# A modulation row multiplied inside the expert loop, a fused tail, constants loaded ahead, and stores from SyncE

### Which function is being tuned?

```python
def hier_moe(h, ...):          # 512 tokens of 1024, 32 experts, every token goes to two of them
    ...                        # weight (n_tok, 2), expert (n_tok, 2)
    def expert_block(args):
        xblk, e = args
        a = jax.nn.silu(xblk @ w_gate[e]) * (xblk @ w_up[e])
        return a @ w_down[e]
    yb = lax.map(expert_block, (xb, block_expert)).reshape(cap, d)
    return segment_sum(yb * buf_w[:, None], buf_tok, ...)      # two weighted rows per token

xl = xl + mod_l[5] * hier_moe(hl, *moe_w)    # mod_l[5]: one row of 1024, the same for all tokens
return rmsnorm(xl, g_final)                  # (1, 512, 1024)
```

### Which lines change?

Five things are changed. The row `mod_out` is multiplied into each block's result in the expert loop, by one more VectorE instruction on 64x1024 with a semaphore of its own, for which ScalarE's store now waits. In the tail the four VectorE instructions of a token tile become two. The two constant rows are loaded ahead of the loop, as soon as GpSimd's splits are done. VectorE waits for these rows before the loop and not after it. The four stores to the output are issued by SyncE.

```diff
@@ SyncE, after the expert loads
+            for i in range(NC_LAT):
+                sp.wait_ge(fin_ok, i + 1)
+                sp.dma_start(out[0][P * i:P * i + P, :], yg[2 * i]).then_inc(out_done, 16)
+            sp.wait_ge(out_done, 16 * NC_LAT)
@@ GpSimd
             pool.wait_ge(mod_out_s, 16)
-
-            pool.wait_ge(blocks_done, 1)
-            pool.wait_ge(idx_ok, 1)
+            pool.wait_ge(split_ok, 8)
             pool.dma_start(mod_out, mod_scr.partition_broadcast(P)).then_inc(mod_in_s, 16)
             pool.dma_start(g_last, g_final.partition_broadcast(P)).then_inc(mod_in_s, 16)
+            pool.wait_ge(idx_ok, 1)
+            pool.wait_ge(blocks_done, 1)
             ...
-            for i in range(NC_LAT):
-                pool.wait_ge(fin_ok, i + 1)
-                pool.dma_start(out[0][P * i:P * i + P, :], yg[2 * i]).then_inc(out_done, 16)
-            pool.wait_ge(out_done, 16 * NC_LAT)
@@ ScalarE, end of a block
                         for half in range(2):
                             A(y_low[0:BS, 512 * half:512 * half + 512], bank[3 + half][BS:2 * BS, :], ACT.Copy).then_inc(y_lo, 1)
-                        act.wait_ge(y_ok2, blk * 2 + 4)
+                        act.wait_ge(y_scaled, blk + 1)
                         act.dma_start(y_scr[blk], y_sb[0:BS, :]).then_inc(y_out, 16)
@@ VectorE
+            dve.wait_ge(mod_in_s, 32)
             with dve.Fori(0, NE // 2, 1) as ep:
                 ...
                             v.tensor_tensor(y_sb[0:BS, 512 * half:512 * half + 512], bank[3 + half][0:BS, :],
                                             y_low[0:BS, 512 * half:512 * half + 512], ALU.add).then_inc(y_ok2, 1)
+                        dve.wait_ge(y_ok2, blk * 2 + 4)
+                        v.tensor_tensor(y_sb[0:BS, :], y_sb[0:BS, :], mod_out[0:BS, :], ALU.mult).then_inc(y_scaled, 1)
             ...
-            dve.wait_ge(mod_in_s, 32)
             for i in range(NC_LAT):
                 dve.wait_ge(yg_in[i], 32)
                 a, b = yg[2 * i], yg[2 * i + 1]
-                link(v.tensor_scalar(a, a, wtok[0][:, i:i + 1], None, ALU.mult))
-                link(v.scalar_tensor_tensor(a, b, wtok[1][:, i:i + 1], a, ALU.mult, ALU.add))
-                link(v.tensor_tensor(a, a, mod_out, ALU.mult))
-                v.tensor_tensor(a, a, xltok[:, i, :], ALU.add).then_inc(fin_ok_pre, 1)
+                link(v.scalar_tensor_tensor(a, a, wtok[0][:, i:i + 1], xltok[:, i, :], ALU.mult, ALU.add))
+                v.scalar_tensor_tensor(a, b, wtok[1][:, i:i + 1], a, ALU.mult, ALU.add).then_inc(fin_ok_pre, 1)
```

More of the change, by code:

```diff
@@ L415, in build @@
             sem("aT_ok"), sem("y_ok2"), sem("y_out"))
-        fin_ok_pre = sem("fin_ok_pre")
+        fin_ok_pre, y_scaled = sem("fin_ok_pre"), sem("y_scaled")
         mod_out_s, mod_in_s, yg_in, fin_ok = (
```

### What does the profiler show before the change?

The page is one execution under the profiler, slowest core; times in us unless marked ns, Lnnn a source line. Parts: engine busy times, 40 slices in busy tenths (PEclk is TensorE's granted clock), DMA queues, the critical chain, the costliest instruction groups (busy, mean ns, idle before and its releaser), DMA issues.

```text
span 1768.9 us, 25056 instructions
## 1 busy us (share of the span) xinstructions
PE 1563.8 (88%) x9881; PEld 1047.6 (59%) x9882; DVE 860.5 (49%) x1270; ACT 412.9 (23%) x815; POOL 471.3 (27%) x314
## 2 busy tenths in 40 slices
PE   4999998959999998879699999864999999999990
PEld 2688445648788785555578778743444444444440
DVE  2898303573446675437736945335333333323335
ACT  2422104313002124631200110024222222222221
POOL 2332201143643314334545555503000000000002
PEclk9999999979999998889889999986999999999995
DMA  9212512001221213338023412550899999999964
GB/s 324 89 48 95 143 48 84 12 1 48 95 96 56 89 48 143 143 118 310 1 95 119 143 48 96 194 143 1 343 430 429 428 430 428 428 431 428 428 256 172
DMA packets 66941, 329.95 MB, mean 187 GB/s; under 512 B 3868, under 2 KB 4236, under 8 KB 53824
## 3 DMA queue, kind: packets, MB, share of 16 engines
q1 hardware_dynamic: 58320, 292.56, 41.9%
q0 software_dynamic: 5504, 27.76, 4.5%
q10 hardware_dynamic: 3056, 8.79, 1.3%
HBM read 311.98 MB, written 17.13 MB: 186 GB/s over the span
## 4 chain that ended last, share of the span: by engine, by line
PE 70%; DVE 12%; DMA 9%; ACT 4%; issue 2%; SPq 1%; ACTq 1%; POOL 0%; DVEq 0%; POOLq 0%
PE bank L871 33%; PE bank L1194 9%; DMA arena<-in_w_exp_up_dram 6%; PE bank L1211 5%; PE bank L915 5%; PE bank L1172 4%; PE bank L947 3%; PE bank L1019 3%; PE bank L934 2%; DMA arena<-in_w_ada_dram 2%; PE bank L1201 1%; DVE arena L1924 1%; ACT arena L1408 1%; DVE w_high L1530 1%; DMA arena<-in_w_in_dram 1%
## 5 line engine op out<-in xcount | busy, mean ns | idle before, releaser
L563 POOL TENSOR_TENSOR ring_low<-arena,w_high 128x1024 fp32r<-128x1024 f32 x104 | 263.1, 2534 | 329.5 <-DVE w_high L1530 329.5
L1194 PE MATMUL bank<-arena 128*64 128x512 f32 x1056 | 233.9, 593 | 6.4 <-DMA arena<-in_w_exp_up_dram 5.4
L871 PE MATMUL bank<-hT_low,w_high 128*128 128x512 f32 x576 | 227.2, 394 | 0.0
L1530 DVE CAST w_high<-arena 128x1024 fp32r<-128x1024 f32 x104 | 98.5, 953 | 189.4 <-PE bank L871 133.4
L1194 PEld LDWEIGHTS bank<-arena 128*64 128x64 f32 x1056 | 75.1, 137 | 159.0 <-issue 145.5
L871 PE MATMUL bank<-h_high,w_high 128*128 128x512 f32 x384 | 151.9, 396 | 0.6 <-DVE arena L1755 0.6
L871 PE MATMUL bank<-h_high,ring_low 128*128 128x512 f32 x384 | 150.3, 391 | 0.0
L1643 DVE SCALAR_TENSOR_TENSOR arena<-arena,vec 128x512 f32<-128x512 f32 (+1 forms) x156 | 133.5, 856 | 5.5
L748 POOL DMA_DIRECT2D arena<-mod_scr x1 | 0.6, 563 | 499.1 <-ACT ms L1507 499.1
L1172 PEld LDWEIGHTS bank<-arena 128*128 128x128 bf16 x3264 | 104.3, 99 | 40.3 <-issue 40.3
L871 PEld LDWEIGHTS bank<-hT_low,w_high 128*128 128x128 f32 x576 | 110.2, 191 | 22.6 <-issue 0.2
(11 more groups left out here) (397 smaller groups left out, 2597.9 us busy)
## 6 DMA issues: line engine op xcount, KB each, us to landing
arena<-in_w_exp_gate_dram SPq DMA_DIRECT2D x32, 2048.0 KB, 16.6
arena<-in_w_exp_up_dram SPq DMA_DIRECT2D x32, 2048.0 KB, 19.6
arena<-in_w_exp_down_dram SPq DMA_DIRECT2D x32, 2048.0 KB, 17.9
arena<-in_w_in_dram SPq DMA_DIRECT2D x22, 2048.0 KB, 7.7
arena<-in_w_ada_dram SPq DMA_DIRECT2D x12, 2048.0 KB, 8.6
arena<-in_w_branch_dram SPq DMA_DIRECT2D x6, 2048.0 KB, 7.9
y_scr<-arena ACTq DMA_DIRECT2D x33, 256.0 KB, 7.7
arena<-a_scr POOLq DMA_DIRECT2D x4, 2048.0 KB, 9.0
```

Of the source, the lines that this page charges most:

```text
L563: g.tensor_tensor(raw_tile(u, ring_low), raw_tile(u), w_high[u % NHI].bitcast(f32), ALU.subtract).then_inc(w_lo, 1)
L871: ins = mm(bk(gi)[:, 0:n_tok], a[:, k, :], b, start=k + j == 0, stop=(k, j) == (KT - 1, 2))
L1194: ins = mm(bank[1 + j][at:at + BS, :], xg[:, k, :], w[:, k, :], start=k < 2, stop=k >= KT - 2)
L1530: v.tensor_copy(w_high[u % NHI], raw_tile(u)).then_inc(w_hi, 1)
```

### How long did it take before?

| what | us |
|---|---|
| median of three runs (lowest, highest) | 1772.09 (1771.64, 1774.39) |
| the profiled execution's own time | 1770.64 |
| its span | 1768.9 |
| TensorE busy | 1563.8 (88%) |
| VectorE busy | 860.5 (49%) |
| ScalarE busy | 412.9 (23%) |
| GpSimd busy | 471.3 (27%) |
| last result store issued by ScalarE, end of the loop | 1724.18 |
| last store to the output issued | 1760.92 |

### Faster or slower?

New time over old: 1.0159, so slower.

| what | before | after |
|---|---|---|
| median, us | 1771.87 | 1799.24 |
| lowest to highest, us (4 runs each) | 1771.31 to 1774.39 | 1794.06 to 1809.33 |
| ratio, with its 95% interval | | 1.0159 [1.0113, 1.0204] |
| span of the profiled execution | 1768.9 | 1796.9 |
| first to last gate copy of the expert loop (line 1493, 32 transitions) | 468.5 | 508.9 |

The change makes the kernel 27 us slower; the interval goes from 20 to 36 us. In the two traces the loop's 32 transitions grow by 40.4 us and the last block by 1.2 us, and the tail shrinks by 13.8 us. With 0.2 us from ahead of the loop that is the 28.0 us between the two spans.

What follows compares the result with a forecast made beforehand. The prediction took TensorE as nearly always busy in the expert loop, with ScalarE's chain almost as long; the loop's +34 us less the tail's 10 us gave +24 us, taken a little lower: 1794 us, range 1781 to 1805.

Steps and rivals of the forecast that it cites:

- loss in the expert loop: Expert loop: 38 us of slips plus 1.3 us behind the last block, less 5.4 us of weight waits, net +34 us.
- gain in the tail: Tail: earlier gathers about 2 us, less VectorE work 7.6 us, stores from SyncE perhaps 0.5 us; 10 us in all.
- The slip per block: Expert loop: the multiply delays about half of 32 block transitions by 1.3 us, the others by 1.1 us; 38 us.
- The 1.1 us: Slip of 16 transitions where ScalarE waits for TensorE, since the timeline shows the product done 0.1 us ahead.
- The waits for expert weights: Expert loop: TensorE's 5.4 us of waits for expert weights are covered by the slower pace.
- The step of the loop that failed: Expert loop: net +34 us, from slips of 38 us, 1.3 us behind the last block and 5.4 us of covered waits.
- The tail's arithmetic: Tail: each of four tiles loses multiplies of 0.7 and 1.22 us, 7.6 us in all, as VectorE sets the pace.
- The earlier gathers: Tail: gathers start 1.4 us earlier without two constant rows ahead, and share no transfers with them; about 2 us together.
- The stores from SyncE: Tail's end: issuing the output stores from SyncE gives perhaps 0.5 us.
- The early loads of the rows: Ahead of the expert loop: loading the constant rows early costs nothing lasting.
- strongest way to the other side: Expert loop: slack in ScalarE's register loads before the gate copy absorbs the multiply, only the tail counts, 1762 us; faster 0.07.

### Why was the prediction right on the whole, and which of its terms missed?

The forecast was 1794 us with a range of 1781 to 1805, and the kernel takes 1799.24 us. It was built from a loss in the expert loop (+34 us) and a gain in the tail (-10 us). Both signs were right and both sizes too small: +41.6 us with the last block, and -13.8 us.

**The main cause** is where the multiply stands. It sits between a block's last addition and the store that ScalarE issues, and ScalarE reaches the next block's gate copy only after that store and the register loads of the loop, 2.0 or 2.4 us later in most blocks. From the gate copy run the addition, the Silus and the product for which TensorE waits. TensorE's waits for this product rose from 1.2 to 39.2 us. With the same number of VectorE multiplies, made on other data, and the store no longer waiting for them, the kernel took 1759.67 us and these waits were 0.6 us; with no multiply at all it took 1760.63 us. Both kernels leave the modulation out of the output. So about 39 us hang on the place of the multiply in ScalarE's order, and nothing measurable on VectorE's time for it.

**The slip per block** was forecast as 1.3 us in the transitions where ScalarE was bound by issue and 1.1 us in the others, 38 us in all. The waits rose by 38.0 us, but that they agree so well is partly luck. Of the 32 waits eight were 0.8 to 0.9 us, seventeen 1.1 to 1.5 us, six 1.55 to 2.66 us, where the stretch from store to gate copy was 2.7 to 3.8 us, and one was none; sixteen of 1.24 us and sixteen of 0.83 us would be 33 us. The 1.1 us rested on a product that was done 0.1 us ahead of its matmuls. In those blocks of the kernel before, the gate copy had itself waited for TensorE's gate matmuls, so ScalarE had more slack than that, some 0.4 us by the waits of 0.83 us.

**The waits for expert weights**, 5.4 us before, were forecast to vanish behind the slower pace, and are 0. The median time from issue to landing of the up weights fell from 19.6 to 12.9 us. When the multiply was taken off the path, 6.3 us of them came back. The same 50 us in the later part of the loop, before and then after (last three numbers: granted clock, DMA share, GB/s), show what stood behind them:

```profile
1600.00:1650.00 50.00, 49.48 (x537) 25.26 (x535) 15.16 (x30) 11.91 (x24) 0.00 (x0) 1.00 1.01 429
```

```profile
1600.00:1650.00 50.00, 47.37 (x476) 24.01 (x474) 18.28 (x32) 11.48 (x22) 0.00 (x0) 0.97 0.78 315
```

Over its 32 transitions the kernel before moved 421 GB/s at a DMA share of 0.99, with TensorE busy for 462.0 of 468.5 us. The weights of 32 experts are 201 MB; at 429 GB/s I estimate 469 us for them. So the loads had as little room as TensorE and ScalarE, and with the multiply off the path the loop fell back to about that length, 468.2 to 469.0 us. In the kernel after, the 32 transitions moved 387 GB/s and the loads paused as in the second row: they no longer set the pace.

**The step of the loop that failed** is that only waits were counted, and nothing was put down for matmuls that run slower behind them. 38.0 - 5.4 gives 32.6 us, and the 32 transitions grew by 40.4 us. Most of the other 7.8 us is TensorE's clock. At 1.2 GHz instead of 2.4 GHz it ran for some 3 us in each of four blocks, behind waits of 1.55 to 1.82 us for the product. The stretches of the kernel after around one of them (the third number from the right is the granted clock):

```profile
1641.00:1643.50 2.50, 0.72 (x25) 0.60 (x21) 1.14 (x2) 1.64 (x3) 0.00 (x0) 1.00 1.00 426
1643.50:1645.00 1.50, 1.46 (x13) 1.46 (x14) 0.01 (x1) 0.00 (x0) 0.00 (x0) 0.73 1.00 426
1645.00:1647.40 2.40, 2.40 (x48) 2.35 (x45) 0.41 (x1) 0.00 (x0) 0.00 (x0) 0.50 1.02 437
```

```profile
1643.54 1.41 PE L1201 MATMUL bank<-arena 128*128 128x64 f32 x8 [1.82 <-DVE arena L2069]
1644.74 2.77 PE L1172 MATMUL bank<-arena 128*128 128x64 bf16 x48
```

The 48 gather matmuls take 2.77 us; at the full clock, in most blocks, they take 1.57 us. Such a transition takes 17.1 to 17.5 us and not 15.3 or 15.7, so I estimate some 1.5 us for each, 6 us in all; about 2 us I leave unexplained. The Trainium skill, TensorE: Matmul & The Clock Gate (Part 1: The HAM clock gate), says that the clock has these two levels and that activity decides between them. By that rule, the trace agrees: it shows 1.00 and 0.50, and the falls come where TensorE had idled longest but for two cases, told below.

**The tail's arithmetic** was forecast as 7.6 us, from one product of 1.22 us and one scaling of 0.7 us less in each of four tiles, with VectorE setting the pace. From the first VectorE instruction on gathered rows to the end of the last normalisation the trace lost 7.64 us. The scaling had taken 0.74 to 0.91 us in the trace before.

**The earlier gathers** were forecast as 2 us and gave 0.94. The two loads that stood ahead of them had taken 1.4 us to issue, but with them gone GpSimd still needed 1.48 us from the end of the loop to its first gather, against 2.14 us before. So the gathers started 0.7 us earlier, and not 1.4.

**The stores from SyncE** were forecast as 0.5 us, for issue and landing, and that step failed most: the end of the kernel came 5.2 us sooner. Landing is indeed only a little faster, 2.6 us against 2.9. The Trainium skill, DMA: Bandwidth & Descriptors (Specifications), puts the first byte at about 1 us for a DMA of GpSimd and 0.6 us for one of SyncE. That difference of 0.4 us is near the 0.3 us between these landings, and is not the 5.2 us. The rest lies behind the last byte. With only the stores moved to SyncE in the kernel before, the stretch behind the last normalisation went from 8.28 to 3.08 us and the time from 1771.71 to 1764.95 us.

**The early loads of the rows** were forecast to cost nothing lasting. With no multiply, and the loads and their wait in place, the 32 transitions took 468.2 us, as long as in the kernel before.

The forecast's strongest way to the other side, 1762 us with the multiply absorbed, names the time that the kernel has if the multiply is off the path (1759.67 us). It didn't come about, because the register loads follow the store in ScalarE's own order and had little or no slack in front of the gate copy. The two sums that missed, by +7.6 us in the loop and by -3.8 us in the tail, partly cancelled, so that 1794 us lies as near to 1799.24 us as it does is partly luck.

### What carries over to other kernels?

Before work is moved into a loop because an engine has room there, ask who waits for its result, and what that engine's own sequencer does next in order: here VectorE was busy for 152 of 468.5 us and had room for 40 us of products, but ScalarE stood behind each of them and took the next block's first instruction with it. A distance of the kind "store, then 2.0 to 2.4 us of nothing but issue, then the next instruction" is occupied time. The parts of a change should be priced one by one: here the tail and the stores gained 12 us, and one multiply in the wrong place lost 39. A kernel that keeps the multiply and has another engine issue the block's store was not tried.

### What did the runs show of the hardware that was not expected?

**TensorE's clock can fall behind a single short wait, and doesn't always.** In the kernel after TensorE was busy for 471 of the 508.9 us of the loop's transitions. Its waits of 0.81 to 1.46 us left the clock at 2.4 GHz; behind four waits (1.55, 1.65, 1.77 and 1.82 us) it fell to 1.2 GHz for some 3 us. One wait of 1.64 us and one of 2.66 us had no fall behind them, so the wait's length alone doesn't decide. With the multiply made twice the waits were 2.0 to 3.0 us, but for one of 0.93 us, and 16 of the 32 transitions took 18 to 20 us, where 16.5 to 17.0 us is the usual length at full clock.

**A kernel whose last transfers are issued by GpSimd ended later.** In the kernel before nothing moved any more for the last 5 us of the span; in the kernel after it was about 1 us, and likewise in the kernel before with only its stores moved to SyncE. The DMA share and the GB/s in 40 slices of the last part, first of the kernel before (1758 to 1769 us), then of the kernel after (1786 to 1797 us):

```profile
DMA  0000000039999349989200000000000000000000
GB/s 0 0 0 0 0 0 0 0 149 432 372 432 402 119 194 387 447 372 417 90 0 0 0 0 0 0 0 0 0 0 0 0 0 0 0 0 0 0 0 0
```

```profile
DMA  9910000000059999100000000399993499993000
GB/s 417 387 60 15 0 0 0 0 0 0 0 209 402 432 372 432 60 0 0 0 0 0 0 0 0 134 402 402 432 402 134 164 417 372 432 402 119 0 0 0
```

What the core does in those 5 us no row shows, and it was not tried further. GpSimd's eight gathers are in both kernels, so it is not its use as such, but its stores or its waiting for them at the end.
